# A head's output projection of an mLSTM layer runs inside the next head, with loads reordered around a head's stores

## The chip, the cores and the metric

The kernel runs on one core of a Trainium2 chip. The metric is the device time of one execution in microseconds (us). Before the change it was 3008.89 us, the median of three runs (3006.01, 3008.89 and 3014.58). Engines are named as in the profile: PE is TensorE's matmul side and PEld its weight loads, DVE is VectorE, ACT is ScalarE, POOL is GpSimd, and SP is SyncE, which here issues nearly all DMAs.

## What is computed

One inference step of a two-layer decoder for 1024 prompt tokens and 8 sample tokens, model width 1024. Layer 0 is an mLSTM mixer and a convolutional feed-forward; layer 1 is latent attention and a feed-forward. The change touches the mLSTM mixer of layer 0 alone:

```python
def mlstm_mixer(h, w_in, b_gates, g_head, w_out, state):
    proj = h @ w_in
    q, k, v, o, gates = jnp.split(proj, ...)          # 4 heads: q, k 128 wide, v, o 256 wide
    ...
    hh, new_state = mlstm_chunkwise(...) or mlstm_recurrent(...)
    hh = rms_norm(hh.transpose(0, 2, 1, 3), g_head)
    hh = hh.reshape(bsz, s, vd).astype(h.dtype) * jax.nn.sigmoid(o)
    return hh @ w_out, new_state
# around it: x = x + gt1 * mix, with gt1 from ada_mod(c, w_ada, b_ada, 6)
```

## The kernel before

**Layout.** Activations lie feature-major, so a projection is a product of a stationary 128x128 weight tile with 1032 moving columns (three thirds of 344). Each float32 weight is split into a rounded head and a rest (`w_hi`, `w_lo`), each activation too (`hnh`, `hnl`), and three products are summed: 9 matmuls for one 128x128 tile, 72 for one weight unit of 128x1024, all in the helper `products` (line 630).

**Weight units.** SP loads units of 512 KB in a fixed order into two raw buffers (`load_unit`, line 540). POOL splits them into head and rest (`split_unit`, lines 550 and 555) in ring buffers, and waits ahead of each split until the PE has finished the fill that last used that ring buffer. The PE waits for the split (`w_split`). Beside these, the modulation matrix comes in units of 512 KB as well (`load_ada`, line 569) into two more raw buffers; a head uses twelve of them, two after each of six projections (`pe_ada_units`, line 589), every four units being turned and added to `mod` (`dve_ada_rows`, `pe_ada_turn` at line 611, `dve_ada`). A unit's load waits until the unit two places ahead of it has been used.

**A head** (`head(h)` in `pe_mlstm`, four heads in sequence, the last three in a hardware loop). The PE runs, in this order: projections q, k, v0 and v1 (fills 0 to 3), each followed by two modulation units; transposes of k, v0 and v1 (line 1181) and the products of keys and queries (line 1190); projection o0 with the chunk recurrence of the 1024 prompt tokens woven in (lines 1204 to 1208); projection o1 with the sample tokens' state work woven in (lines 1215 to 1232); transposes of the two halves of h (line 1260); and the output projection `pe_down` (eight fills, two units `UW0` and `UW1` in the new names), whose inputs `o_head` and `o_rest` are made by DVE (lines 1451, 1459) and ACT (line 1333) from the transposed h and the sigmoid of o. DVE adds each of the eight fills to x (`dve_add_down`, lines 685 to 691).

**PSUM.** Fills alternate between two slots of three banks, by the parity of the fill's number. `take` makes the PE wait until the slot's former contents have been read, `fl` waits for a fill to be complete, `ev` for it to be read.

**SP's order in a head** h of 1 to 3 (`sp_mlstm`, lines 1054 to 1062): units q and k, modulation units 0 and 1, then a wait for `head_free` (DVE has finished the head before), the stores of the head's states (1 MB of `C_sample` among them, lines 1029 to 1035), a wait for those stores, the loads of the new head's rows and states (`row_bcast` 1032 KB, `state_s` 1024 KB and two small ones, lines 1021 to 1025), and then unit v0, modulation units 2 and 3, unit v1, and so on. Every DMA issue is in SP's program order, so a wait there holds back all that comes behind.

## Time and profile before

| | before |
|---|---|
| median of three runs | 3008.89 us |
| the profiled execution, its own time | 3011.35 us |
| its span | 3009.2 us |
| PE busy in the span | 2806.4 us (93%) |
| DVE busy | 1460.3 us (49%) |
| POOL busy | 1521.5 us (51%) |
| ACT busy | 550.1 us (18%) |
| share of the DMA engines used by the main queue | 20.3% |
| the four heads of the mLSTM layer | about 85 to 617 us of the span |

The page gives the engines' busy times and the chain of work that ended last, of which the PE holds 87%. The window from 85 to 617 us is the part to which the change belongs; the views used for it are the chain in order of time, the list of waits, the timeline of single engines, the busy time and granted clock of chosen stretches, and the DMA issues with their time to landing.

### The profile page before, as it was taken

The page shows a single profiled execution, that of the slowest core. Times are in us where ns is not written, and L with a number is a line of the kernel's source. Part 1 is how long each engine was busy: PE and PEld are TensorE (multiplying, and loading weights), DVE is VectorE, ACT ScalarE, POOL GpSimd, SP SyncE. Part 2 cuts the span into 40 slices and gives each one's busy share as a digit, 9 for nine tenths or more (in the row PEclk, how much of TensorE's full clock was granted, in tenths as well). Part 3 has the DMA queues.
Part 4 walks back from the last instruction along what each step waited for, and adds up shares of the span by engine and source line. Part 5 has one row for each costly group of instructions (what it writes and reads, how often), then busy time and mean ns, then how long its engine had stood idle before and what let it go on. Part 6 is the DMA issues. An engine that isn't in the chain of part 4 may idle for free.

```text
span 3009.2 us, 42646 instructions
## 1 busy us (share of the span) xinstructions
PE 2806.4 (93%) x16960; PEld 2536.2 (84%) x16960; DVE 1460.3 (49%) x2015; ACT 550.1 (18%) x717; POOL 1521.5 (51%) x1593
## 2 busy tenths in 40 slices
PE   5999999999999999999768999998879999999997
PEld 3888888879999999999756666666659999999996
DVE  3441423364444444444755565665345544444444
ACT  3212021330000000001332323232221010000002
POOL 3433333275555555554644646454136655556554
PEclk9999999999999999999878999999889999999998
DMA  5333323232222222221100000002411111111111
GB/s 214 113 100 112 94 97 112 67 107 83 79 77 70 70 77 70 70 76 43 54 33 15 18 15 25 10 23 70 123 56 50 49 49 48 43 49 43 48 42 66
DMA packets 93752, 199.89 MB, mean 66 GB/s; under 512 B 25210, under 2 KB 52218, under 8 KB 92830
## 3 DMA queue, kind: packets, MB, share of 16 engines
q1 hardware_dynamic: 91026, 196.27, 20.3%
q10 hardware_dynamic: 2640, 2.44, 0.3%
q8 instruction: 58, 0.95, 0.1%
q14 instruction: 28, 0.23, 0.0%
HBM read 188.07 MB, written 10.61 MB: 66 GB/s over the span
## 4 chain that ended last, share of the span: by engine, by line
PE 87%; DVE 6%; SPq 2%; ACT 2%; POOL 1%; issue 1%; DMA 1%; POOLq 0%; DVEq 0%; ACTq 0%
PE ps L630 70%; PE ps L1812 4%; PE ps L1833 3%; PE ps L589 2%; PE ps L1785 1%; PE ps L1764 1%; SPq L2068 1%; PE ps L611 1%; SPq L2065 1%; DVE k_rest L1993 1%; SPq L2066 1%; PE ps L1730 1%; PE ps L1215 1%; DMA ada_raw_start<-in_ada_units 1%; PE ps L1206 0%
## 5 line engine op out<-in xcount | busy, mean ns | idle before, releaser
L550 POOL TENSOR_TENSOR w_hi<-w_raw,ones 128x256 fp32r<-128x256 f32 x684 | 521.4, 794 | 1051.2 <-PE ps L630 938.5
L555 POOL TENSOR_TENSOR w_lo<-w_raw,w_hi 128x256 fp32r<-128x256 f32 x684 | 624.9, 943 | 13.4
L630 PE MATMUL ps<-hn_head_f,w_hi 128*128 128x344 f32 x2112 | 451.5, 322 | 11.5 <-DVE hn_rest_f L782 11.5
L630 PE MATMUL ps<-hn_rest_f,w_hi 128*128 128x344 f32 x2112 | 448.6, 321 | 0.0
L630 PE MATMUL ps<-hn_head_f,w_lo 128*128 128x344 f32 x2112 | 446.2, 320 | 0.0
L630 PEld LDWEIGHTS ps<-hn_head_f,w_hi 128*128 128x128 f32 x2112 | 354.5, 188 | 24.1 <-issue 19.5
L630 PEld LDWEIGHTS ps<-hn_rest_f,w_hi 128*128 128x128 f32 x2112 | 357.3, 189 | 0.0
L630 PEld LDWEIGHTS ps<-hn_head_f,w_lo 128*128 128x128 f32 x2112 | 352.6, 188 | 0.0
L685 DVE SCALAR_TENSOR_TENSOR x<-ps,mod,x 128x688 f32<-128x688 f32 x208 | 194.3, 934 | 312.7 <-PE ps L630 312.7
L630 PE MATMUL ps<-h_head,w_hi 128*128 128x344 f32 x1056 | 226.4, 323 | 7.5 <-DVE h_rest L932 7.5
L630 PE MATMUL ps<-h_head,w_lo 128*128 128x344 f32 x1056 | 226.5, 323 | 0.0
L630 PE MATMUL ps<-h_rest,w_hi 128*128 128x344 f32 x1056 | 224.5, 321 | 0.0
L911 DVE TENSOR_SCALAR norm_buf_f<-a_ext,conv_w_now 128x1024 f32<-128x1024 f32 x44 | 43.9, 998 | 352.4 <-ACT a_ext L982 346.4
L1570 POOL TENSOR_TENSOR p_first<-p_first,p_later 128x896 f32<-128x896 f32 (+6 forms) x112 | 143.1, 1278 | 101.2 <-PE ps L1833 62.2
L630 PEld LDWEIGHTS ps<-h_head,w_hi 128*128 128x128 f32 x1056 | 178.4, 189 | 16.5 <-issue 8.4
L630 PEld LDWEIGHTS ps<-h_head,w_lo 128*128 128x128 f32 x1056 | 179.8, 190 | 0.0
L630 PEld LDWEIGHTS ps<-h_rest,w_hi 128*128 128x128 f32 x1056 | 178.0, 190 | 0.0
L989 ACT ACTIVATE h_head<-h_tmp 128x1032 fp32r<-128x1032 f32 x44 | 46.9, 1066 | 593.1 <-PE ps L630 507.9
L630 PE MATMUL ps<-hn_head_m,w_hi 128*128 128x344 f32 x600 | 139.8, 342 | 12.0 <-DVE hn_rest_m L782 6.7
L2016 DVE TENSOR_REDUCE neg_max<-ps 128x1 f32<-128x1024 f32 (+7 forms) x128 | 92.2, 753 | 83.6 <-PE ps L1787 82.1
L630 PE MATMUL ps<-hn_head_m,w_lo 128*128 128x344 f32 x600 | 131.4, 329 | 0.0
L630 PE MATMUL ps<-hn_rest_m,w_hi 128*128 128x344 f32 x600 | 130.9, 328 | 0.0
(409 smaller groups left out, 4383.7 us busy)
## 6 DMA issues: line engine op xcount, KB each, us to landing
w_raw<-in_w_units SPq DMA_DIRECT2D x187, 512.0 KB, 3.4
ada_raw<-in_ada_units SPq DMA_DIRECT2D x96, 512.0 KB, 4.2
ada_raw_start<-in_ada_units SPq DMA_DIRECT2D x16, 512.0 KB, 15.0
x<-in_x SPq DMA_DIRECT2D x8, 516.0 KB, 6.5
row_bcast<-row_scratch SPq DMA_DIRECT2D x4, 1032.0 KB, 6.0
out_y<-y_tiles SPq DMA_DIRECT2D x8, 516.0 KB, 3.0
state_s<-in_state_C SPq DMA_DIRECT2D x4, 1024.0 KB, 8.2
out_C_sample<-state_s SPq DMA_DIRECT2D x4, 1024.0 KB, 10.3
```

The source lines that it names most:

```text
L550: ins = pool.tensor_tensor(hi[s][:, k:k + 2, :], raw[u % 2][:, k:k + 2, :], ones[:, :].unsqueeze(1).to_broadcast([P, 2, P]), ALU.mult)
L555: ins = pool.tensor_tensor(lo[s][:, k:k + 2, :], raw[u % 2][:, k:k + 2, :], hi[s][:, k:k + 2, :].bitcast(F32), ALU.subtract)
L589: mm = nc.tensor.matmul(ps[q:q + 32, bank, :], sc[:, kt * NC9:kt * NC9 + 32], w[:, 4 * k:4 * k + 4, :].rearrange("p q c -> p (q c)"), star ...
L611: mm = pe.matmul(ps[:, bank, k * NC9:(k + 1) * NC9], ada_rows[g >= G_FF - 1][:, bank - 6, k * P:(k + 1) * P], sel[:, :], start=True, stop= ...
L630: mm = nc.tensor.matmul(out(c), w, v[:, a:b], start=(first and p_ == 0), stop=(last and p_ == 2))
L685: dve.scalar_tensor_tensor(x[:, m, 0:2 * CH].rearrange("p (c n) -> p c n", n=CH), v[:, 0:2, :], g, x[:, m, 0:2 * CH].rearrange("p (c n) -> ...
L911: S_dve.done(dve.tensor_scalar(cv[:, 0:SEQ], a[:, 2:2 + SEQ], w(2), w(3), ALU.mult, ALU.add))
L989: act.activation(F["hh"][:, f, :], F["htmp"][:, f, :], ACT.Copy).then_inc(hh_ready, 1)
L1570: pool.tensor_tensor(p0[:, j * P:SEQ], p0[:, j * P:SEQ], probabilities(N, h, j), ALU.add)\
L1812: pe.matmul(ring_slot(step, n, c), a[e][r, tk], b[e][r, q0 + c:q0 + c + n], start=(p_ == 0), stop=(p_ == 2 and c > 0))
L1833: mm = pe.matmul(ps[HALF[half], 6 + e, (t0 // 2) * P:512], N["v"][:, j, c:c + 64], tiles[:, t0 - j::2, :], start=(j == 0), stop=(j == NCK ...
L2016: dve.tensor_reduce(N["nm"][:, h % 2, qt:qt + 1], ring_slot(step, (qt + 1) * P), AX.X, ALU.max, negate=True).then_inc(ring_free[F % 3], 1)
```

## The change

Five things are edited together.

- **The output projection of head h** no longer runs at the end of head h but inside head h+1, after its v1 projection and ahead of its transposes; that of the last head runs behind the loop (`o_down`). DVE's `dve_add_down` moves with it. Fills are renumbered (`K_DOWN` to `K_HS`), and their slots follow.
- **Buffers** are laid out anew so that the projection's inputs survive until then: `o_head` lies over `h_tokens`, `o_rest` over `p_m` and `wk`, and a fifth weight buffer over `decay` and `qw` takes the q unit. ACT therefore evacuates q only after `o_rest` is written, and writes `o_head` only after both halves of h are transposed.
- **Units** are loaded and split in a new order: q, k, `UW1`, v0, v1, `UW0`, o0, o1. POOL splits q, k and `UW1` behind the chunks and o0 of the head before, and v0 behind its samples.
- **SP** issues the loads of q, two modulation units, k, `UW1`, v0, modulation units 0 and 1, and v1 ahead of the wait for `head_free`; the head's stores, the wait for them and the head's loads follow, then modulation units 2 and 3, `UW0` and the rest.
- **The end of a head**: the first half of h is transposed into the slot that projection o1 leaves (`K_HS` = 20, with the parity of 18), the second into the slot of the samples; before it was the other way round. DVE copies the last modulation rows ahead of the reciprocal that frees the samples' slot, and the PE turns them right behind the transposes.

Pure renamings of fill numbers (for example `T(7)` to `T(K_QK)`) are left out here.

```diff
 U_HEAD, UPH = 1, 8
-U_FF0 = U_HEAD + HEADS * UPH
+U_LOOP = U_HEAD - 2
+UQ, UK, UW1, UV0, UV1, UW0, UO0, UO1 = range(UPH)
+U_LAST = U_LOOP + HEADS * UPH
+U_FF0 = U_LAST + 2
 FF_UNITS = 3 * NF
 U_DKV = U_FF0 + FF_UNITS
...
-T_N1 = T_HEAD + HEADS * TPH
+K_DOWN, K_TURN, K_QK, K_O0, K_CHUNK, K_O1, K_SAMP, K_HS = 4, 12, 15, 16, 17, 18, 19, 20
+T_LOOP = T_HEAD - KT
+T_LAST = T_LOOP + HEADS * TPH
+T_N1 = T_LAST + KT
...
-    dm, p_ = R("decay", [P, NCK, P]), R("p_m", [P, SEQ])
-    wk, qw = R("wk", [P, NCK, P]), R("qw", [P, SEQ])
-    R.at = o_pair
-    oh, ol = R("o_head", [P, 2, NT], F32R), R("o_rest", [P, 2, NT], F32R)
+    dm, qw = R("decay", [P, NCK, P]), R("qw", [P, SEQ])
+    o_late = R.at
+    p_, wk = R("p_m", [P, SEQ]), R("wk", [P, NCK, P])
+    R.at = o_late
+    ol = R("o_rest", [P, 2, NT], F32R)
+    R.at = o_pair + 16512
     o_hs = R.at
+    oh = Region(o_hs)("o_head", [P, 2, NT], F32R)
     hs = R("h_tokens", [P, NCK, DV + 1])
...
-    R = Region(o_va)
+    R = Region(o_hs + 8256)
     hi.append(R("w_hi3", [P, KT, P], F32R))
     lo.append(R("w_lo3", [P, KT, P], F32R))
     assert R.at <= o_bc
+    R = Region(o_pair)
+    hi.append(R("w_hi4", [P, KT, P], F32R))
+    lo.append(R("w_lo4", [P, KT, P], F32R))
+    assert R.at <= o_late
...
-        if u < U_FF0:
-            return [0, 1, 0, 1, 0, 0, 1, 0, 3][0 if u == U_GATES else 1 + (u - U_HEAD) % UPH]
-        return (u - U_FF0) % 3
+        if u < U_LOOP + UPH:
+            return [0, 1, 0, 1, 0, 0, 1][u]
+        if u < U_LAST:
+            return [4, 0, 3, 1, 0, 1, 0, 1][(u - U_LOOP) % UPH]
...
-        if isinstance(h, int) and h == 0:
-            return lambda k: T_HEAD + k - (k < 3)
-        return lambda k: T_HEAD + k
+        if isinstance(h, int):
+            return lambda k: T_HEAD + k - (k < 3) if k < K_DOWN else T_LOOP + k
+        return lambda k: T_LOOP + k
+
+    def head_unit(h, k):
+
+        if isinstance(h, int):
+            return U_HEAD + {UQ: 0, UK: 1, UV0: 2, UV1: 3, UO0: 4, UO1: 5}[k], 0
+        return U_LOOP + k, UPH
 
...
+        def unit(h, k):
+            load_unit(U_LOOP + k, h, UPH, at={UQ: 2, UK: 2, UW1: -1, UV0: 1, UV1: 1, UW0: -5, UO0: 0, UO1: 0}[k])
...
         head_loads(0)
-        rest_of_head(0, range(4, 7))
-        units(0, [7])
+        for k in range(2):
+            load_unit(U_HEAD + 4 + k)
+            ada(0, 3 + k)
         with sp.Fori(1, HEADS) as h:
-            units(h, range(2))
-            ada(h, range(2))
+            unit(h, UQ)
+            for k in range(2):
+                load_ada(4 * G_HEAD - 2 + k, h, 4 * GPH)
+            unit(h, UK)
+            unit(h, UW1)
+            unit(h, UV0)
+            ada(h, 0)
+            unit(h, UV1)
             sp.wait_ge(head_free, h)
             head_outs(h - 1)
             sp.wait_ge(head_out, 64 * h)
             head_loads(h)
-            rest_of_head(h, range(2, 7))
-            units(h, [7])
+            ada(h, 1)
+            for j, k in enumerate((UW0, UO0, UO1)):
+                unit(h, k)
+                ada(h, 2 + j)
+        for k in range(2):
+            load_unit(U_LAST + k)
+        for k in range(2):
+            load_ada(4 * G_HEAD + 4 * GPH * HEADS - 2 + k)
...
+        first = head_fill(0)
+        for u, k in ((2, 0), (3, 1), (4, 3), (5, 2)):
+            split_unit(U_HEAD + u, 0, 0, first(k), 0)
+        used = {UQ: K_CHUNK - TPH, UK: K_O0 - TPH, UW1: K_CHUNK - TPH, UV0: K_SAMP - TPH, UV1: 1, UW0: 2, UO0: 3,
+                UO1: K_DOWN + KT - 1}
+        with nc.gpsimd.Fori(1, HEADS) as h:
+            for k in range(UPH):
+                split_unit(U_LOOP + k, h, UPH, T_LOOP + used[k], TPH)
+        split_unit(U_LAST, 0, 0, T_LAST - TPH + K_O0, 0)
+        split_unit(U_LAST + 1, 0, 0, T_LAST - TPH + K_CHUNK, 0)
...
+            if not isinstance(h, int):
+                o_down([U_LOOP + UW0, U_LOOP + UW1], h, UPH, T(K_DOWN), TPH)
+
...
             pe.wait_ge(hs_ready, 1 + h)
             for j in range(2):
-                take(T(13 - j), h, TPH)
+                k = K_HS + j
+                take(T(k), h, TPH)
                 for c in range(NCK):
-                    mm = pe.transpose(flat(T(13 - j), P, c * P), hs[:, c, j * P:(j + 1) * P], ident[:, :])
+                    mm = pe.transpose(flat(T(k), P, c * P), hs[:, c, j * P:(j + 1) * P], ident[:, :])
                 mm.then_inc(full, 1)
-            pe_down([U_HEAD + 6, U_HEAD + 7], h, UPH, T(14), TPH,
-                    [(M["oh"][:, j, :], M["ol"][:, j, :]) for j in range(2)],
-                    lambda j: pe.wait_ge(hho_ready, 1 + j + 2 * h))
             pe_ada_turn(G_HEAD + 2, 6, h, GPH)
+
+        def o_down(us, h, per, T, tper):
+
+            pe_down(us, h, per, T, tper, [(M["oh"][:, j, :], M["ol"][:, j, :]) for j in range(2)],
+                    lambda j: pe.wait_ge(hho_ready, j - 1 + 2 * h))
 
         head(0)
         with pe.Fori(1, HEADS) as h:
             head(h)
+        o_down([U_LAST, U_LAST + 1], HEADS, 0, T_LAST, 0)
+
 
     def act_mlstm(M):
         act = nc.scalar
@@ -1280,6 +1316,8 @@
                 fl(act, T(k), h, TPH)
...
+            if not isinstance(h, int):
+                act.wait_ge(hho_ready, 2 * h)
...
                 act.wait_ge(of_ready, j + 1 + 2 * h)
+                if j == 0:
+                    fl(act, T(K_HS + 1), h, TPH)
                 act.activation(M["oh"][:, j, :], M["of"][:, j, :], ACT.Copy).then_inc(oh_ready, 1)
...
+            ev(dve, T(0), h, TPH)
...
+            if not isinstance(h, int):
+                dve_add_down(T(K_DOWN), h, TPH, GT1, M["tmp"])
+            S.done(dve.memset(M["va"][:, :, DV:DV + 1], 1.0))
...
+            dve_ada_rows(G_HEAD + 2, 6, h, GPH)
             dve.wait_ge(samp_dev, 1 + h)
-            dve.reciprocal(sd[:, 1, :], M["sv"][:, 1, :]).then_inc(free[T(11) % 2], 1)
-
-            ev(dve, T(11), h, TPH)
...
-                of, T2 = M["of"], T(13 - j)
-                ev(dve, T(8 + 2 * j), h, TPH)
+                of, T2 = M["of"], T(K_HS + j)
...
-            dve_ada_rows(G_HEAD + 2, 6, h, GPH)
             dve.sem_inc(head_free, 1)
-            dve.wait_ge(a_free, G_HEAD + 2 + h * GPH)
-            dve_add_down(T(14), h, TPH, GT1, M["tmp"])
             dve_ada(G_HEAD + 2, 6, h, GPH)
+            dve.wait_ge(a_free, G_HEAD + GPH + h * GPH)
 
         head(0)
         with S.loop(1, HEADS, M["dve_per"]) as h:
             head(h)
```

## Rows read from the trace of the kernel before

**Rows 1.** The chain in order of time: start us, length us, what.

```profile
187.43 25.17 PE ps L630 x144
...
324.26 24.62 PE ps L630 x144
348.88 0.79 PE ps L611 x8
349.67 11.43 PE ps L630 x72
361.10 1.00 PE ps L589 x8
362.10 11.54 PE ps L630 x72
...
460.54 25.06 PE ps L630 x144
...
688.59 22.82 PE ps L630 x144
```

**Rows 2.** Stretches: length, busy time per engine, granted clock, DMA share, GB/s.

```profile
317.99:349.52 31.53, 27.22 (x172) 26.98 (x169) 17.18 (x28) 2.47 (x3) 5.29 (x8) 0.95 0.69 156
181.32:213.40 32.08, 27.93 (x173) 27.73 (x170) 17.36 (x28) 2.47 (x3) 5.44 (x8) 0.89 0.64 153
454.27:486.39 32.12, 27.82 (x173) 27.58 (x170) 17.32 (x28) 2.48 (x3) 5.45 (x9) 0.89 0.60 152
...
400.47:408.08 7.61, 5.65 (x54) 5.40 (x50) 3.95 (x5) 6.93 (x18) 7.45 (x12) 1.00 0.62 207
```

**Rows 3.** Waits of the PE, heads only: us in total, times, longest.

```profile
PE ps L630 <- DVE o_rest L1459: 16.5, 4, 4.3
PE ps L1181 <- ACT wk L1295: 7.4, 4, 2.0
```

**Rows 4.** Timeline, end of the second head: start us, length us, engine, line.

```profile
317.30 1.03 ACT L1330 ACTIVATE norm_buf_m<-ps 128x1032 f32<-128x1032 f32 x1
...
317.99 1.97 PE L1260 MATMUL ps<-ident,h_tokens 128*128 128x128 f32 x16
...
319.12 1.28 DVE L1451 SCALAR_TENSOR_TENSOR norm_buf_m<-ps,g_head_now,norm_buf_m 128x1024 f32<-128x1024 f32 x1 [2.00 <-PE ps L1260]
```

**Rows 5.** Timeline of SP's DMA issues, between the second and third head.

```profile
324.25 0.35 SPq L1029 DMA_DIRECT2D out_C_prompt<-state_p  x1
...
336.82 0.35 SPq L1021 DMA_DIRECT2D row_bcast<-row_scratch  x1
...
339.10 0.50 SPq L540 DMA_DIRECT2D w_raw<-in_w_units  x1
```

**Rows 6.** DMAs issued from 336 to 341 us: KB each, us to landing.

```profile
w_raw<-in_w_units SPq DMA_DIRECT2D x1, 512.0 KB, 8.6
```

**Rows 7.** Modulation units loaded with an empty queue, at 318 us.

```profile
DMA to landing us min/median/max: 3.6/3.9/4.3
```

**Rows 8.** Granted clock (the figure after POOL) behind two idle stretches of the PE.

```profile
324.30:328.00 3.70, 3.70 (x16) 3.70 (x17) 1.65 (x2) 0.00 (x0) 0.00 (x0) 0.63 0.62 173
...
596.70:600.00 3.30, 3.26 (x20) 3.26 (x21) 1.85 (x3) 0.00 (x0) 0.00 (x0) 1.00 0.89 201
```

**Rows 9.** Timeline: DVE beside a busy POOL, then DVE and PE without it.

```profile
373.72 2.83 POOL L550 TENSOR_TENSOR w_hi<-w_raw,ones 128x256 fp32r<-128x256 f32 x4 [5.81 <-PE ps L630]
...
375.27 0.60 DVE L1367 TENSOR_TENSOR n_s<-n_s,kiw 128x8 f32<-128x8 f32 x1
...
447.04 0.17 DVE L1428 COPY s_den<-ps 128x8 f32<-128x8 f32 x1 [1.04 <-PE ps L1225]
...
448.09 0.18 DVE L1435 TENSOR_TENSOR s_sq<-s_h 128x16 f32<-128x16 f32 x1
...
451.12 0.71 PE L1232 MATMUL ps<-s_sq,ones 128*128 128x8 f32 x4
```

**Rows 10.** Timeline of DVE: the last fill of an output projection is read.

```profile
350.24 0.15 DVE L691 TENSOR_TENSOR x_samples_add<-ps,mod 128x8 f32<-128x8 f32 x1
```

129 lines of the change are left out of this document (59 added, 70 removed).

## The prediction

> **What bounds the kernel now.** I read the chain in order of time first. In the mLSTM layer it is one engine, the PE, working through a fixed order, and what a change can bring there is the time in which the PE stands still or runs at the lower clock. The list of waits then says where it stands still: 16.5 us in four waits of the output projection for DVE's `o_rest`, and 7.4 us in four waits of the transposes for ACT's `wk` [rows 3]. The reader should see that only the first is large. Next I took stretches from the first transpose of h in one head to the first matmul of the next head's q projection. The three last 31.53, 32.08 and 32.12 us, together 95.73 us [rows 2]. In each lie 2 us of transposes [rows 4], the wait, the output projection and one turn of modulation rows (0.79 us) [rows 1]. The projection itself took 25.17, 24.62 and 25.06 us, where the same number of matmuls, 144, takes 22.82 us in the feed-forward [rows 1]. The difference is the clock: behind the wait the granted clock over 3.7 us was 0.63 of full speed, so part of it ran at 1.2 GHz instead of 2.4; yet behind the last head's wait, of nearly the same length, it stayed at 1.00 [rows 8]. A wait of this size costs itself and, more often than not, some 2 us behind it.
>
> **The end of a head, three times.** The projection moves away and q of the next head follows the transposes and the turn. What must be ready for q is its slot. The first half of h now goes into the slot of projection o1, which ACT's sigmoid frees at 318.33 (317.30 + 1.03), where the transposes now start at 317.99 [rows 4]: 0.35 us later. Half of 1.97 us of transposes later DVE can read it, but it has first to copy modulation rows and do a few small ones; it starts, I estimate, near 319.9 instead of 319.12 and takes 1.28 us [rows 4], so the slot is free near 321.3. The second half and the turn (0.79) end at about the same time. So q starts 3.35 us behind the old start of the transposes. Old: 95.73. New: 3 x (3.35 + 22.82) = 78.5 us, with the projection at the full clock, as it now follows v1 without a pause. **Saved: 17.2 us.** The inputs are ready tens of us before they are used, so nothing takes the place of that wait. At the last head, where nothing follows, the wait stays; the turn (0.79 us) moves into it and the transposes start 0.35 us later: saved 0.4 us.
>
> **Ahead of the transposes of k and v, three times.** From the last modulation matmuls to the start of o0 it took 7.61 us [rows 2], of which nearly 2 were the wait for `wk`, itself held up by ACT's evacuation of v1, a table load and the exponential. The output projection now hides those. But the second transpose needs the slot of the projection's last fill, which DVE finishes at 350.40 (350.24 + 0.15), 1.5 us after the projection's end at 348.88 [rows 10, 1], and the first transpose covers 1 us of it; the third again waits for `wk`, the product behind for `v_aug`. These three short waits come to about 1.7 us in place of the old 2.0 [rows 3]: 7.3 us instead of 7.61, saved 0.3 each, 0.9 us. Bounds: 0 if the slots only change the name of the wait, 2 x 3 = 6 us if nothing of it is left.
>
> **What SP's order does to the PE.** This is the term that decides. Modulation units 2 and 3 are needed when k's projection ends. Their loads still stand behind the wait for `head_free`, the stores, the wait for the stores and the head's loads. Before, 25 us of output projection lay between `head_free` and q; now q starts before `head_free` comes (old: 324.25 - 317.99 = 6.3 us behind the first transpose; new q: 3.35). In the second head's times: the stores are issued at 324.25, the head's loads from 336.82, and the first load behind these at 339.10 [rows 5]; this one, 512 KB behind 2 MB, needed 8.6 us to land [rows 6]. The next load in that place is now modulation unit 2. With `head_free` 0.35 us later it lands at 339.10 + 0.35 + 8.6 = 348.05. Unit 3 follows by its bytes: 2.5 MB landed in the 10.9 us from 336.82 to 347.7, so 512 KB take 2.2 us, and it is there at 350.25; its two pairs of matmuls take 0.5 (half of 1.00 [rows 1]), end 350.75. The PE: q at 317.99 + 3.35 = 321.34, and from the start of q to the end of k's projection 362.10 + 11.54 - 349.67 = 23.97 us [rows 1], so k ends at 345.3 and the modulation matmuls would end at 346.3. **Stall: 4.4 us a head, 13.2 us for three.** Everything behind these matmuls on the PE (v0, v1, the projection, the chunks) is pushed back by it, as the PE has one order. From below it is bounded by nothing lost, if the loads come as with an empty queue (3.6 to 4.3 us [rows 7]) and the stores are quicker; from above by about 6 us, if both loads crawl beside the states. I take 4.4, as the row of 8.6 us is for exactly this place in the queue. The stall comes in two pieces, about 2.7 and 1.7 us; behind such pauses the clock fell at some and not at others [rows 8]. At 2 us a fall, and half of them, I add 1.0 us a head: 3.0 us.
>
> The DMA page of the Trainium skill ("DMA: Bandwidth & Descriptors", section "Queues, rings and completion order") has each DMA engine consume its ring in order, which speaks against this order of loads: a small load cannot pass the states in front of it. By that rule the 13.2 us stand; the 8.6 us of the trace agree, against 3.9 with an empty queue. If requests could pass each other, the sum would be some 16 us lower.
>
> **What moves with the loads.** The head's rows and states land at about 346, 25 us into q and k, and DVE's decay, `qw` and `prod` come after. None is used before the turn behind v1 or the chunks, some 30 us on: nothing. v1's unit and modulation units 0 and 1 are loaded before `head_free` and land in time. `UW0` is split behind v0, o0 behind v1, o1 behind the projection, each with 6 us of POOL work and 12 us or more until its use: nothing. ACT's evacuation of q waits for `o_rest`, ready some 6 us before q is complete: nothing. The stores and the feed-forward's first loads at the end are as before.
>
> **POOL beside the samples.** Three splits (q, k, `UW1`, about 17 us) now run behind the chunks while DVE does 13 small operations for the samples and the tokens' scales. One with two SBUF inputs took 0.60 us beside a busy POOL and such ones take 0.18 without [rows 9]: 0.43 more. The cover: DVE idles 1.04 us ahead of the second chain, whose end at 448.27 is 2.85 us before the PE wants it at 451.12 [rows 9]. If 8 of 13 are held, 3.4 us, the cover of 3.9 holds; if all, 5.6 - 3.9 = 1.7 us. I take 0.5 a head for three heads (the last has one split less there): 1.5 us; from below it is nothing, as a busier POOL can't help.
>
> **Sum.** Saved 17.2 + 0.4 + 0.9 = 18.5; lost 13.2 + 3.0 + 1.5 = 17.7. Net 0.8 us less than the profiled execution's 3011.35: 3010.5. The median of the three runs is 2.5 us lower than that execution, so the forecast for a median is **3008.1 us**. About 0.3% (9.0 us: 2999.9 to 3017.9) is what a measurement of this kernel can tell from no change.
>
> **Rivals.**
> - *The loads come in time.* Stores and loads are quicker than in the old trace because nothing else wants the queue, and k's modulation matmuls don't wait. For it: the queue is used to a fifth, and a load alone lands in 3.9 us [rows 7]. Against it: SP can't issue before the stores have landed, and from the first store to the head's loads went 12.6 us [rows 5]. Then 16.2 us of loss go: 3008.1 - 16.2 = 2991.9. Chance 0.22.
> - *POOL's splits slow the samples' chain.* All 13 operations are held (1.7 us beyond the cover), the long multiplication of `h_tokens` is stretched by half (1.1 us), and the PE, now waiting ahead of the squares, loses another 2.1 us to the clock: 4.9 us a head, 14.7 in three, in place of the 1.5 taken: 3021.3. It decides from 3.8 us a head on. For it: 0.60 against 0.18 us [rows 9]. Against: the cover. Chance 0.18.
> - *The projection's wait only changes place:* the q projection waits as long for its slot as the output projection did for its input. Then 3 x 4 us of the saving go, and with the stall it is 3020. `o_rest` isn't on q's path, only one read of 1.28 us is, so 0.02.
>
> The GpSimd page of the skill ("GPSIMD Engine Reference", the table ahead of "Terminology") says that GpSimd shares its SBUF interfaces with VectorE and contends with VectorE instructions that have two SBUF inputs. It is the second rival's mechanism, and about eight of the thirteen are of that kind; the trace agrees with 0.60 us.
>
> **How the numbers follow.** The forecast, saving and stall cancelling, has 0.58 and a range of its own of 3000 to 3017 (stall 2 to 6 us a head, clock 0 to 2). The first rival is all faster, the other two slower: faster 0.22, same 0.58, slower 0.20. The range reaches to both: 2991 to 3020.
>
> **What would show it.** Right: the PE's wait for `o_rest` once instead of four times; a new wait of modulation matmuls for `ada_raw` of about 2.7 and 1.7 us behind k's projection in heads two to four, and a load of `ada_raw` with 8 us or more to landing; output projections of 22.8 us in the loop; q 3.3 us behind the first transpose of h; o0 7.3 us behind the projection. Wrong: no wait on `ada_raw`, then the time is near 2992; or squares (line 1232) waiting for `s_sq`, then it is over 3010. The forecast hangs most on when the stores have landed.

## The result, and the profile after

The changed kernel took 3023.87 us (median of 11 runs, 3017.64 to 3032.49), the kernel before 3011.59 us on the same chip (11 runs, 3006.01 to 3019.83): a ratio of 1.0042 with a 95% interval of 1.0033 to 1.0051. It is slower, by 12.3 us (0.4%), and 3.9 us above the top of the range. The profiled execution took 3026.16 us with a span of 3024.2 us.

The page of the changed kernel, its engines and its instruction queue:

```profile
span 3024.2 us, 42667 instructions
...
PE 2815.3 (93%) x16960; PEld 2545.0 (84%) x16960; DVE 1462.0 (48%) x2015; ACT 550.8 (18%) x717; POOL 1527.3 (51%) x1593
...
q8 instruction: 76, 1.25, 0.2%
```

The PE executes the same 16960 matmuls, but is busy for 8.9 us more than before (2806.4): the same matmuls ran more often at the lower clock. The rest of the added span is standing still. The queue that brings instructions moved 76 packets; in the page of before these were 58.

The waits of the PE from 60 to 680 us (us in total, times, longest) answer to [rows 3]:

```profile
PE ps L645 <- issue: 13.1, 4, 3.9
PE ps L604 <- DMA ada_raw<-in_ada_units: 7.7, 3, 4.0
...
PE ps L645 <- DVE o_rest L1503: 3.3, 1, 3.3
PE ps L1210 <- ACT wk L1333: 3.2, 4, 1.5
...
PE ps L1210 <- DVE x_samples_add L706: 2.1, 3, 0.7
PE ps L645 <- DVE hn_rest_f L797: 2.0, 5, 0.9
PE ps L1292 <- ACT norm_buf_m L1368: 1.7, 4, 0.4
...
PE ps L645 <- DVE norm_buf_m L1495: 0.8, 1, 0.8
```

The wait for `o_rest` is there once instead of four times, as intended, and the modulation's wait for `ada_raw` has appeared. What the prediction doesn't have is the first line: 13.1 us in four pieces in which the PE waited for nothing that the profile shows.

The PE's timeline (start us, length us, engine, line), first at the entry to the second head, which is no jump in the code, then at the two jumps back of the PE's hardware loop. It answers to [rows 4]:

```profile
180.39 1.94 PE L1292 MATMUL ps<-ident,h_tokens 128*128 128x128 f32 x16 [0.42 <-ACT norm_buf_m L1368]
182.16 0.96 PE L626 MATMUL ps<-ada_select,ada_rows_m 128*128 128x9 f32 x8
183.92 0.74 PE L645 MATMUL ps<-hn_head_m,w_hi 128*128 128x344 f32 x3 [0.81 <-DVE norm_buf_m L1495]
...
323.34 1.94 PE L1292 MATMUL ps<-ident,h_tokens 128*128 128x128 f32 x16 [0.42 <-ACT norm_buf_m L1368]
325.11 0.96 PE L626 MATMUL ps<-ada_select,ada_rows_m 128*128 128x9 f32 x8
329.89 0.42 PE L645 MATMUL ps<-hn_head_m,w_hi 128*128 128x344 f32 x1 [3.82 <-issue]
333.18 0.94 PE L645 MATMUL ps<-hn_head_m,w_hi 128*128 128x344 f32 x2 [2.87 <-issue]
...
473.58 0.65 PE L645 MATMUL ps<-hn_head_m,w_hi 128*128 128x344 f32 x1 [3.87 <-issue]
476.79 0.94 PE L645 MATMUL ps<-hn_head_m,w_hi 128*128 128x344 f32 x2 [2.57 <-issue]
```

At the entry by straight code, q follows 3.53 us behind the first transpose of h (183.92 - 180.39; predicted 3.35) and waits 0.81 us for its slot. At the jumps one matmul comes, and then another pause: 3.82 + 2.87 = 6.7 us and 3.87 + 2.57 = 6.4 us. In the kernel before the same jump lay behind the output projection and cost nothing: the turn of modulation rows ends and q begins at 349.67 [rows 1].

The DMA view of the changed kernel from 324 to 334 us (packets, MB, share of the 16 engines) has, among 969 packets:

```profile
q8 instruction: 2, 0.03, 1.5%
```

The same view from 350 to 600 us, while the loop runs its later turns, separates the two kernels. In the kernel before its list of queues has one line, that of the data:

```profile
q1 hardware_dynamic: 8790, 22.31, 28.2%
```

In the changed kernel the same list has the queue of instructions too:

```profile
q8 instruction: 15, 0.25, 0.4%
```

So in the kernel before the PE's two jumps back (349.7 and 486.4 us) were free with nothing fetched behind them: from 337 to 600 us it has no packet of instructions at all. In the changed kernel 15 packets of 16 KB come in the 250 us. A turn holds the same 808 matmuls in both. In their first turns the old loop drew 6 packets (213.4 to 349.7 us) and the new one 7 (183.9 to 326.1 us): about the same code, lying otherwise in pieces of 16 KB. That this is why it isn't kept any more is a reading; no run moved the loop's start to test it.

Now the loads. SP's issues behind the first head, what landed of those from 202 to 206 us (KB each, us to landing), and the PE that waits, answering to [rows 5] and [rows 6]:

```profile
187.37 0.38 SPq L1050 DMA_DIRECT2D out_C_prompt<-state_p  x1
...
199.80 0.35 SPq L1042 DMA_DIRECT2D row_bcast<-row_scratch  x1
...
202.37 2.04 SPq L584 DMA_DIRECT2D ada_raw<-in_ada_units  x2
...
ada_raw<-in_ada_units SPq DMA_DIRECT2D x2, 512.0 KB, 10.0
...
212.05 3.17 PE L604 MATMUL ps<-ada_raw,silu_c 128*32 128x512 f32 x8 [3.97 <-DMA ada_raw<-in_ada_units]
```

The stall is where it was expected, 3.97 us and a second piece inside the 3.17 us that eight matmuls of 1.0 us now take. In the third and fourth heads no such wait is left: the PE had already lost the time at its jump, and the loads came in under it.

The output projection in the loop, from the chain in order of time, answers to [rows 1]; the stretch from the transposes of k to o0 answers to the last of [rows 2] (length, busy time of PE, PEld, DVE, ACT, POOL, granted clock, DMA share, GB/s):

```profile
242.20 22.87 PE ps L645 x144
```

```profile
264.91:272.02 7.11, 5.84 (x52) 5.35 (x50) 5.51 (x9) 5.34 (x16) 5.60 (x8) 1.00 0.01 2
```

Both are as predicted: 22.87 us for 22.82, and 7.1 us for 7.3. One view is left, on which the prediction laid no weight: the four stretches from the first matmul of the sample tokens' rows (line 1215, now 1244) to the first transpose of h. First the kernel before, then the changed one:

```profile
158.87:181.32 22.45, 22.45 (x126) 20.15 (x126) 8.76 (x27) 3.31 (x6) 6.38 (x10) 0.85 0.18 60
297.07:317.99 20.92, 20.91 (x126) 18.62 (x126) 8.76 (x27) 3.27 (x6) 6.46 (x10) 0.92 0.20 69
...
570.08:590.99 20.91, 20.91 (x126) 18.61 (x126) 8.76 (x27) 3.26 (x6) 5.62 (x8) 0.92 0.04 16
```

```profile
157.45:180.39 22.94, 22.52 (x126) 20.18 (x126) 11.02 (x24) 3.66 (x6) 18.55 (x24) 0.85 0.17 61
297.26:323.34 26.08, 25.66 (x126) 23.32 (x126) 10.24 (x24) 3.61 (x6) 18.48 (x24) 0.74 0.16 57
...
584.38:610.47 26.09, 25.65 (x126) 23.31 (x126) 8.32 (x24) 3.62 (x6) 5.50 (x8) 0.74 0.00 1
```

The same 126 matmuls take 20.91 us at a granted clock of 0.92 before and 25.65 us at 0.74 after; 20.91 x 0.92 = 19.2 and 25.65 x 0.74 = 19.0 are the same work. The PE doesn't wait for anyone here but 0.42 us for the sigmoid (0.35 predicted). Over the four heads that is 16.0 us (101.2 - 85.2), 1.7 us of it those waits and 14.3 us clock.

### The profile page after: what moved, and what is told of

The parts are those of the page before. It is cut to its first block, busy times and chain, and to the rows that moved or that the text cites. A ratio compares the mean times of both kernels' runs of the same rounds, so it can differ in the third digit from the quotient of the medians.

```text
span 3024.2 us, 42667 instructions
## 1 busy us (share of the span) xinstructions
PE 2815.3 (93%) x16960; PEld 2545.0 (84%) x16960; DVE 1462.0 (48%) x2015; ACT 550.8 (18%) x717; POOL 1527.3 (51%) x1593
## 4 chain that ended last, share of the span: by engine, by line
PE 81%; DVE 6%; issue 4%; POOL 3%; SPq 2%; DMA 2%; ACT 2%; POOLq 0%; DVEq 0%; ACTq 0%
PE ps L645 66%; PE ps L1855 4%; PE ps L1876 3%; PE ps L604 1%; PE ps L1828 1%; POOL w_hi L563 1%; POOL w_lo L568 1%; PE ps L1807 1%; SPq L2108 1%; DVE norm_buf_f L792 1%; DVE k_rest L2036 1%; DVE neg_max L2059 1%; PE ps L626 1%; PE ps L1773 1%; SPq L2109 1%
## 5 line engine op out<-in xcount | busy, mean ns | idle before, releaser
L645 PE MATMUL ps<-hn_head_m,w_hi 128*128 128x344 f32 x600 | 148.3, 358 | 27.0 <-issue 13.1
L645 PEld LDWEIGHTS ps<-hn_head_m,w_hi 128*128 128x128 f32 x600 | 109.7, 206 | 43.1 <-issue 34.5
```

Of the source, the lines that this page charges most:

```text
L645: mm = nc.tensor.matmul(out(c), w, v[:, a:b], start=(first and p_ == 0), stop=(last and p_ == 2))
```

## The experiments

In the following, S-H is that stretch from the samples' rows to the transposes of h (four a kernel), and H-T is the way from the transposes of h to the transposes of k in the next head (three a kernel; it holds q to v1, and the output projection on one side or the other). Both are differences of starts in the PE's timeline. In the trace of before H-T is 82.88 + 82.48 + 82.94 = 248.3 us, in that of the changed kernel 84.52 + 85.19 + 85.07 = 254.8 us. The pause at the jump and the late loads both lie in H-T.

### The jump back taken away

```diff
         head(0)
-        with pe.Fori(1, HEADS) as h:
+        for h in range(1, HEADS):
             head(h)
```

(and, so that heads 1 to 3 run the same code as in the loop, `isinstance(h, int)` becomes `isinstance(h, int) and h == 0`.)

> The changed kernel with the PE's loop over heads 1 to 3 written out, so that the PE has no jump back; the other engines keep their loops, and the work is the same. Theory A (the PE's jump back from the end of a head to the q projection now stands behind waits, so the fetch of the instructions behind it is no longer covered; in the trace of the changed kernel the PE stands still 6.7 and 6.4 us there, with releaser issue): both pauses go, about 13 us, and the slow clock behind them, some 3 us; but q then starts early enough in heads 2 and 3 for the modulation units to be late as in head 1, about 4 us each. Net 6 to 10 us less than the changed kernel, 3014 to 3018. Theory B (the pauses come from DVE freeing q's slot late, or from the weight split): the pauses stay, no change. Theory C (my prediction: only late modulation units cost): no change.

Measured: 3015.53 us (12 runs), ratio 1.0025 (1.0013 to 1.0036). Its list of waits:

```profile
PE ps L604 <- DMA ada_raw<-in_ada_units: 17.6, 5, 5.2
```

No line with "issue" is left: the pause was the jump. But H-T is 253.4 us, hardly less, because now all three heads wait for the modulation. In the PE's timeline these waits are 4.99, 3.36 + 0.24 and 5.16 us, together 13.75 us; the rest of the 17.6 is in the feed-forward. Behind each, the eight modulation matmuls take 3.2 us from the first's start to the last's end where they took 1.07, as the second unit lands some 1.3 us behind the first and the clock is low; so they end 19.9 us late in three heads. The prediction had 13.2 for the stall and 3.0 for the clock.

The same edit made in the kernel before, as the control:

> Control: the kernel before with the PE's loop over heads 1 to 3 written out in the same way. Theory A: the jump back of the kernel before stands behind 144 matmuls with no wait between them, which cover the fetch; its trace shows no pause at q. So nothing to gain: within 3 us of the kernel before. If the loop costs something everywhere (register waits, longer issue), it gains 5 us or more here as well.

Measured: 3010.76 us (12 runs), ratio 1.000 (0.9989 to 1.001). In the kernel before the jump costs nothing. Written out, that kernel draws 12 packets of instructions from 350 to 600 us where the loop drew none, at no loss, and over the whole execution 71 where there were 58: the queue brings the PE's code. The control doesn't tell what made the jump free, the projection ahead of it (its theory) or that nothing had to be fetched.

### The late loads taken away

```diff
             sp.wait_ge(head_out, 64 * h)
+            ada(h, 1)
             head_loads(h)
-            ada(h, 1)
```

> The changed kernel with one line moved: modulation units 2 and 3 of a head are issued ahead of the loads of the head's rows and states (2 MB) instead of behind them. Prediction's mechanism (units 2 and 3 land too late behind k's projection): the wait of 4.0 and then 2.1 us in head 1, and the 1.6 us of the other two heads, go: 6 to 8 us less than the changed kernel. Theory A alone: the same pauses of 6.5 us at the two jumps back stay, so it stays above the kernel before by some 5 us.

Measured: 3015.89 us (11 runs), ratio 1.0018 (1.0009 to 1.0027). The waits for `ada_raw` are gone from the heads. H-T is 78.03 us at the first, straight entry and 85.34 and 85.59 us at the two jumps. So a jump costs 7.4 us (85.4 - 78.0; 8.1 against the 77.3 us of a head in the mended kernel, below), about 6.5 us of pause and the rest clock, and here nothing else is late.

### Both

> Both edits: the PE's loop written out and modulation units 2 and 3 issued ahead of the head's rows and states. If theory A and late loads together are the whole loss: 13 us of pauses, 3 us of clock and 6 to 8 us of waits go, 3023.9 - 23 = about 3001, and so some 10 us faster than the kernel before. If a third loss lies elsewhere (the clock beside the samples' work, where the changed kernel's trace shows 5 us more in two heads), it is only 3001 to 3010 and that stretch stays 50 us instead of 46.

Measured: 2996.3 us (6 runs), ratio 0.9953 (0.9938 to 0.9967). H-T, by stretches of its trace:

```profile
183.67:261.61 77.94, 77.05 (x497) 72.50 (x497) 23.68 (x50) 8.60 (x8) 21.19 (x31) 1.00 0.50 144
319.98:397.31 77.33, 76.44 (x496) 72.36 (x497) 23.32 (x50) 8.60 (x8) 21.20 (x31) 1.00 0.50 145
451.35:528.70 77.35, 76.47 (x496) 72.39 (x497) 23.32 (x50) 8.60 (x8) 21.15 (x31) 1.00 0.51 145
```

The clock is at 1.00 throughout and the PE stands still for 0.9 us a head. H-T is 232.6 us, 15.7 less than before (17.2 predicted). Each mending alone leaves H-T at 253.4 or 249.0, both together bring it down by 22 us: the two losses lie over each other, each hiding the other. Whether the mended kernel beats the one before on other chips too stands further below.

### The hardware loop kept, its jump moved

With the loads as in the doubly mended kernel, the loop stays, but a turn of it now begins with the middle of a head and ends with the next head's output projection:

```diff
         head(0)
-        with pe.Fori(1, HEADS) as h:
-            head(h)
+        rest(0)
+        head(1)
+        with pe.Fori(1, HEADS - 1) as h:
+            rest(h)
+            head(h + 1)
+        rest(HEADS - 1)
         o_down([U_LAST, U_LAST + 1], HEADS, 0, T_LAST, 0)
```

(`head` is cut behind the output projection, and its second part is `rest`.)

> The PE keeps its hardware loop, but it is turned round so that the jump back stands behind the output projection (144 matmuls with no semaphore wait of weight between them) instead of ahead of the q projection; modulation units 2 and 3 ahead of the head's rows and states, as in the fourth run. Theory A (an uncovered fetch behind the jump): no pause of 6.5 us anywhere, as in the run with the loop written out: 2996 within 4 us. If instead the loop as such costs 6.5 us a turn in this kernel (registers, waits computed from the loop's index), the pauses stay, only at another place: about 3009.

Measured: 3003.58 us (7 runs), ratio 0.9976 (0.9965 to 0.9987). The 6.5 us are gone, and H-T is 232.9 us, as with the heads written out. The loop has one jump back here, and code is fetched behind it as before: two packets of instructions from 395 to 400 us. What is left is one short pause, ahead of the transposes of k:

```profile
398.22 1.96 PE L1212 MATMUL ps<-ident,norm_buf_m 128*128 128x128 f32 x16 [0.85 <-issue]
```

and that H-T is 78.31 us where the other two are 77.34 and 77.29. So it is not the loop as such: where code has to be fetched, the jump costs 7.4 us behind 2.7 us of transposes and a turn, and 1.0 us behind 23 us of matmuls, in one trace.

### The splits beside the samples moved away

In the doubly mended kernel, POOL splits k and `UW1` behind the samples:

```diff
-        used = {UQ: K_CHUNK - TPH, UK: K_O0 - TPH, UW1: K_CHUNK - TPH, UV0: K_SAMP - TPH, ...
+        used = {UQ: K_CHUNK - TPH, UK: K_SAMP - TPH, UW1: K_SAMP - TPH, UV0: K_SAMP - TPH, ...
```

> The fourth run's kernel with POOL's splits of k and UW1 put behind the samples (fill K_SAMP) instead of beside them; q's split stays. The prediction's rival (POOL's splits slow DVE's small operations beside the samples): that stretch of the PE, from the first row matmuls of the samples to the transposes of h, gets shorter by 1 to 5 us a head and the time falls by 4 us or more against the fourth run. Clock theory (that stretch was 26.1 instead of 20.9 us in most heads only because TensorE's granted clock fell in it, which depends on where in time it falls): the PE waits for none of these operations, so within 4 us of the fourth run, and the stretch is anywhere from 19.4 to 26.1 us.

Measured: 3006.89 us (12 runs), ratio 0.9992 (0.9979 to 1.0005). S-H comes to 95.0 us against 93.8, so POOL's work on these two units isn't what slows that stretch (q's split stays beside it). The changed kernel's own rows say it as well: in its last head POOL is busy for 5.50 us instead of 18.5, and S-H is the same 26.09 us. The edit itself costs: H-T is 244.8 us instead of 232.6, and there are waits for `ada_raw` of 9.9 us in seven pieces. That later splits, which free the raw buffers later, hold back SP's loads is the likely way, not followed in the trace.

### Is it the place in time?

Twelve extra matmuls of 1.9 us ahead of v0 in the first head alone, in the kernel before and in the doubly mended one (they write sums that the fill then overwrites), to shift all that comes behind:

```diff
+        for _ in range(again):
+            for c, (a, b) in enumerate(THIRDS):
+                pe.matmul(slot(T)[:, c, :], hi[s][:, 0, :], xh[:, 0, a:b], start=True, stop=True)
```

> The kernel before with twelve more matmuls (1.9 us of the PE, at the full clock) once, ahead of head 0's first value projection; they are overwritten. Clock theory: the stretch from the samples' first row matmuls to the transposes of h, 22.4, 20.9, 20.9, 20.9 us in the kernel before, takes other values between 19.4 and 26.1 us, because it now falls elsewhere against whatever sets the clock; the time moves by more than the 1.9 us added, up to 20 us more. If the stretch is the same 20.9 us: the changed kernel's 26.1 us come from the change's own operations, and the time is 1.9 us above the kernel before.

> The fourth run's kernel with the same twelve matmuls once ahead of head 0's first value projection. Clock theory: the stretches of 26.1, 26.1, 21.8 and 19.9 us of the fourth run take other values between 19.4 and 26.1, so the time may even fall although work is added: 2990 to 3005. Without it: 2996.3 + 1.9 = 2998, with the same four values.

Measured: 3009.05 us, ratio 0.9992 (0.9983 to 1.0001), S-H 20.91, 20.91, 20.92 and 20.90 us; and 3000.71 us, ratio 0.9964 (0.9952 to 0.9977), S-H 21.41, 22.94, 22.96 and 24.55 us. Without the added matmuls the first of the old order's stretches took 22.45 us, and 22.44 in the control; with them it takes 20.91. The same in each of the four heads of the kernel before:

> The kernel before, with 12 extra matmuls of one weight tile ahead of the v0 projection in each of the four heads (1.9 us at the full clock; they write sums that the fill then overwrites, so the result stays). Nothing of the order of the work changes, but every head is 1.9 us longer, so the stretch with the sample tokens comes at another distance from the one before it. Theory A (the clock of the sample stretch goes by when it comes): the stretch, 20.9 us in each later head of the kernel before, now scatters between 19.4 and 26.1 us as in the changed orders, and the time is 7.6 us plus up to 10 us over the kernel before, up to about 3028. Theory B (it goes by which work lies ahead of it and beside it): the stretch stays at 20.9 us in the later heads and the time is 3011 + 7.6 = 3018.7 us.

Measured: 3020.16 us (5 runs), ratio 1.0033 (1.002 to 1.0046), 8.9 us over before where the added work is 7.6. Its stretches:

```profile
160.97:181.91 20.94, 20.94 (x126) 18.64 (x126) 8.77 (x27) 3.32 (x6) 6.38 (x10) 0.92 0.19 62
...
580.66:601.57 20.91, 20.91 (x125) 18.61 (x125) 8.77 (x27) 3.27 (x6) 5.62 (x8) 0.92 0.05 20
```

All four are 20.9 us, the first again in place of 22.4. This doesn't show that the place in time has no part: in the old order's thirteen stretches of 20.9 us the clock first falls 13.6 to 14.9 us behind the start, so these kernels moved the falls against the stretch by no more than 1.3 us, and where they moved them by more, in the first head, the length changed.

What sorts the stretches of all these traces is the granted clock of their first 6 us. Here are those of the first two in the kernel before (22.45 and 20.92 us), of the second in the changed kernel (26.08), of the first in the shifted mended kernel, and that last stretch as a whole:

```profile
158.87:164.87 6.00, 6.00 (x24) 5.48 (x25) 1.66 (x4) 0.84 (x2) 4.22 (x7) 0.72 0.41 136
297.07:303.07 6.00, 6.00 (x31) 5.14 (x32) 1.66 (x4) 0.79 (x2) 3.91 (x6) 1.00 0.42 150
297.26:303.26 6.00, 6.00 (x24) 5.48 (x25) 1.66 (x4) 0.79 (x2) 5.92 (x9) 0.72 0.30 100
159.05:165.05 6.00, 6.00 (x31) 5.14 (x32) 1.66 (x4) 0.84 (x2) 5.92 (x9) 1.00 0.32 111
159.05:180.46 21.41, 20.98 (x126) 18.65 (x126) 11.32 (x24) 3.67 (x6) 18.65 (x24) 0.92 0.20 72
```

The 21.41 us at 0.92, in the new order and with POOL busy for 18.65 us, stand beside 20.92 us at 0.92 in the old order: 0.49 us more, 0.43 of them the wait for the sigmoid. At the same clock the new order costs this stretch hardly anything else. But in the old order 14 of 16 stretches have the full clock in their first 6 us, in the new order 13 of 44 (eleven traces, those without the edits of the next two sections). Then the changed kernel again:

> The changed kernel once more, one look. If the lower clock in the sample stretches belongs to the kernel, these again take 22.9 us in head 0 and 26.1 us in each of the three later heads. If it goes by chance from execution to execution, at least one of the four differs by over 1 us. The pauses of 6.5 us at the two jumps back must be there again either way.

Measured: 3018.88 us in one execution. The pauses at the jumps are there (12.3 us in the list of waits), but S-H is 23.05, 22.97, 22.94 and 26.10 us:

```profile
436.75:459.69 22.94, 22.50 (x125) 20.16 (x126) 11.02 (x24) 3.62 (x6) 18.55 (x24) 0.85 0.19 63
576.91:603.01 26.10, 25.67 (x126) 23.33 (x126) 8.32 (x24) 3.62 (x6) 5.52 (x8) 0.74 0.00 1
```

A stretch that was 26.1 us at 0.74 in one execution is 22.9 us at 0.85 in another, with the same work on every engine.

### The slots put back

In the doubly mended kernel, the two halves of h take each other's slots, on the PE and on DVE:

```diff
-                k = K_HS + j
+                k = K_HS + 1 - j
```

> The changed kernel with both mendings (the PE's heads written out, second modulation pair ahead of the states), and with one part of the change undone: the first half of h goes again into the slot of the samples, the second into that of the o1 projection. Theory: the slot is no small thing once q follows directly. The h transposes start some 0.4 us earlier a head, but the q projection needs the slot that now holds the second half of h, which DVE has read about 1.3 + 0.7 us later than the first: q waits some 2 us in three heads, net 4 to 5 us more: about 3001 us, against 2996.3 us for the same kernel without the undoing. Rival (slot order is worth nothing): 2996 us. By the list of waits the q products wait 2 us longer for DVE's reading of the second half than the 0.9 us that they wait now.

Measured: 3013.2 us (12 runs), ratio 1.0011 (1.0002 to 1.0021). Its waits:

```profile
PE ps L645 <- DVE norm_buf_m L1495: 7.0, 3, 2.3
...
PE ps L1292 <- DVE s_den L1484: 4.2, 4, 1.0
```

q waits 2.3 us a head where it waited 0.9. The transposes of h don't start earlier but later, as they now wait 1.0 us for DVE's reciprocal, in front of which the change has put a copy of modulation rows. H-T is 240.9 us, 8.6 us more than the 232.3 of the mended kernel's traces, and S-H 99.1 us. So the swap of slots is worth more than was expected of it: 8.6 us in H-T where 4 to 5 were. Of these 4.3 us are q's wait (7.0 instead of 2.7), and the rest goes with the clock, 0.98 in H-T where it was 1.00.

### A pause put back

The kernel before stood still for 2 us ahead of the transposes of k [rows 3]. In the doubly mended kernel ACT writes `wk` twice, so that the PE pauses there again; the same is done to the changed kernel.

```diff
-            for c in range(NCK):
+            for n in range(2 * NCK):
+                c = n % NCK
+                if n == NCK:
+                    A.sync()
                 ins = act.activation(M["wk"][:, c, :], flat(T(K_TURN), P, c * P), ACT.Copy,
```

> The changed kernel with both mendings (the PE's heads written out, second modulation pair ahead of the states), and ACT writes the eight pieces of wk twice, with the same values: 2.2 us more of ACT in each head, so that the PE stands still some 2.7 us (0.5 now) between the transposes of k and v, as it did for 2.0 us ahead of them in the kernel before. Theory (that pause is what kept the clock of the sample stretch in step): the stretch takes 20.9 us in the later heads, 83 to 85 us in four, instead of 93.8, and the added waiting of 4 x 2.2 = 8.8 us is paid back: 2994 to 2998 us. Rival (the pause has nothing to do with it): the stretch scatters from 19.4 to 26.1 us as before and the time is 2996 + 8.8 = 3005 us.

> The doubly mended kernel again, one look. Its sample stretches were 26.08, 26.10, 21.76 and 19.88 us. If they belong to the kernel they come out within 0.1 us; if they go by chance from execution to execution, at least two differ by over 1 us. The time is near 2996 us.

> The changed kernel itself, unmended, with the same doubling of ACT's writes of wk. Theory of the pause: sample stretches of 20.9 us in the later heads instead of 22.9 to 26.1, so 6 to 15 us less against 8.8 us of added waiting: 3012 to 3025 us with stretches of 84 us in sum. Rival: stretches of 22.9 to 26.1 us again, time 3022 + 8.8 = 3031 us.

Measured: 3012.03 us (12 runs), ratio 1.001 (0.9997 to 1.0023), S-H 21.43, 24.54, 21.41 and 24.55 us; 3006.17 us in one execution, S-H 23.04, 26.08, 21.77 and 21.39 us, with H-T at 232.1 us; and 3029.98 us (4 runs), ratio 1.0068 (1.0054 to 1.0083), S-H 21.42, 21.43, 21.37 and 24.55 us. The pause costs its 8.8 us in the mended kernel and doesn't bring 20.9 us back for good, so as a cure it falls. That in its two traces five of eight stretches stand at 21.4 us, which is 20.9 and the sigmoid's 0.42, is suggestive; two traces don't settle it.

### The mended kernel timed again

> The doubly mended kernel, timed beside the changed kernel and the kernel before on one chip. If the two mendings are worth what the first runs showed, it is at a ratio of 0.995 to the kernel before (2996 us) with its interval below 1. If the single execution of 3006 us is the rule, the ratio is 0.998 to 1.000. By the traces, the heads take 453.6 and 455.7 us from the first k transposes to the last h transposes, against 461.5 to 464.6 in the kernel before, which speaks for 0.997.

> The changed kernel on the same chip: 1.004 of the kernel before (1.0033 to 1.0051 in the first runs), so 3022 to 3025 us where that takes 3011. The difference to the doubly mended kernel is then 17 to 28 us.

Measured on one chip: 3004.28 us (9 runs), ratio 0.9978 (0.9968 to 0.9988), and 3021.01 us (6 runs), ratio 1.003 (1.0017 to 1.0042). The mended kernel is faster than the one before on both chips, by 6.6 and 14.8 us, but it was not alike on the two: 0.9953 and 0.9978, with intervals that don't meet. On this chip the two mendings are worth 16.7 us. Its S-H in this trace was 99.7 us in all, its H-T 232.1 us.

## Why the prediction was wrong

Put together, in us of the means of three traces each (before: its own, the control with the loop written out, the one shifted once; changed and mended: the three each that stand above):

| | before | changed | mended |
|---|---|---|---|
| ahead of the first transposes of k | 126.6 | 124.8 | 126.3 |
| H-T, three | 247.5 | 254.2 | 232.3 |
| transposes of k to the samples, four | 131.0 | 129.5 | 129.3 |
| S-H, four | 84.2 | 98.1 | 95.3 |
| behind the last of them | 2417.8 | 2413.8 | 2416.9 |
| span | 3007.1 | 3020.3 | 3000.0 |

**The saving: right.** 17.2 + 0.9 us were predicted. With both losses mended, H-T and the way from the transposes of k to the samples give 15.2 + 1.7 = 16.9 us. q's 3.35 us measured 3.53, the projection's 22.82 us 22.87, and 7.3 us ahead of o0 were 7.1.

**The late modulation loads: right in kind, too small in size.** 13.2 us of stall and 3.0 us of clock were predicted, 16.2 us. In the trace in which nothing hides them, the modulation matmuls end 19.9 us late, and H-T is 253.4 us against 232.3 without the stall, 21.1 us. That the PE's idle time there, 13.75 us, comes so near to the 13.2 is luck: it is nearly all the wait for unit 2, 4.5 us a head where 2.7 were taken, while unit 3 landed only 1.3 us behind it, where 2.2 were taken. Reckoned as the prediction did, to unit 3's landing and 0.5 us for its matmuls, the stall is 15.5 us in three heads. The clock's share was taken too small as well, 3.0 us where 5.6 remain: in all three heads the matmuls behind unit 3's landing took 2.0 us instead of 0.5.

**The first step that failed is "nothing takes the place of that wait".** What took its place is a pause at the PE's jump back, behind which code now has to be fetched. The prediction costed the matmuls, the slots and the inputs of q, but not the jump, which in the trace of before was free [rows 1]. Two things changed there: the output projection no longer lies ahead of the jump, and the loop's code is fetched anew in each turn, where before no packet of instructions came from 350 to 600 us. By the runs either alone makes the jump cheap again: with the projection ahead of it and code to fetch 1.0 us is left (one trace), and in the kernel before there was nothing to fetch. As the changed kernel has it, the jump costs 7.4 to 8.1 us, twice. This didn't simply add up: it lies over the late loads in two of three heads, so H-T is 21.9 us longer than in the mended kernel with both causes at work, 21.1 us with the loads alone and 16.7 us (249.0 - 232.3) with the jumps alone. By H-T the changed kernel is 6.7 us worse than before, where the prediction's terms for it (-17.2 + 13.2 + 3.0) give -1.0.

The runtime page of the Trainium skill ("Runtime: NRT & Kernel Launch", section "Instruction fetch mechanics") says that a taken branch to code that isn't held makes the engine fetch it by DMA before it can go on. The trace agrees, with two packets of the instruction queue and 6.4 to 6.7 us of pause at each jump. It agrees too in that the kernel before, whose loop drew no packets in its later turns, had no pause. The page doesn't say what hides a fetch; the run with the jump behind the output projection, with 0.85 us of pause, does.

**The second step that failed is the term for the samples' stretch.** The prediction took 0.5 us there in each of three heads, 1.5 us in all, for DVE's small operations beside POOL, and nothing for the clock. DVE was slower, as told in the timeline of the changed kernel (the last of these rows was 2.29 us before):

```profile
307.73 0.65 DVE L1456 TENSOR_TENSOR h_den<-h_den,cols_head 128x8 f32<-128x8 f32 x1
...
309.11 0.65 DVE L1460 TENSOR_TENSOR h_var<-h_var 128x8 f32<-128x8 f32 x1
...
310.60 2.77 DVE L1464 TENSOR_TENSOR h_tokens<-h_tokens,h_den 128x2048 f32<-128x2048 f32 x1
```

The cover held, and no wait of the squares came. What the stretch lost is clock. Over all traces in the old order it is 20.9 us in 13 of 16 stretches (the others 19.40, 22.44 and 22.45; sum 336, mean 21.0); in the eleven traces in the new order without the added pause or the slots swapped back it takes values some 1.5 us apart from 19.9 to 26.1 us, mean 23.7 (sum 1043 of 44). That is 2.7 us a head, 0.42 of it the sigmoid's wait, and with four heads over 9 us of clock. In the table S-H is 13.9 us longer, as much as the whole difference of the spans, 13.2 us; H-T's 6.7 us are offset by 1.5 us at the transposes and by 1.8 and 4.0 us ahead and behind, where traces of one kernel differ by up to 7 us (2413.6 and 2421.1 behind, in the mended one). The 0.4 us of the last head can't be read out of that.

**What of it is open.** Shown is that it is the clock and not the work (20.92 and 21.41 us in the two orders at the same 0.92), that it varies from execution to execution of one kernel, that POOL's splits aren't its cause, and that no mending of the two waits removes it. What makes the clock fall early in 31 of 44 stretches of the new order and in 2 of 16 of the old isn't shown. One reading is that it is the order of work. The other is that it is where the stretch falls in time, which the change moves in every head; for it speaks that 1.9 us of matmuls ahead of it took the old order's first stretch from 22.4 to 20.9 us in two kernels. Then part of the 13.9 us is chance of placement and no property of the change. Not tried was to shift the changed kernel in small steps with several traces of each, the new order with the old layout of buffers, or the output projection alone moved back. The TensorE page of the Trainium skill ("TensorE: Matmul & The Clock Gate", "Part 1: The HAM clock gate") has the clock's monitor run freely, so that the same kernel meets it otherwise from run to run. The three traces of the changed kernel agree (101.2, 95.1 and 98.1 us). The old order, 20.9 us in 13 of 16, looks steadier than that, but it too was seen only with falls within 1.3 us of each other in those thirteen.

**The rivals.** The one that the loads come in time didn't come true by itself; made true by hand, together with the jump, it gives 2996 to 3004 us where 2991.9 was worked out. The one of POOL's splits gave 3021.3 us, near the result, and is wrong all the same: its sign would have been in waits of the squares, and there is none. The projection's wait did not merely change place: 0.8 us.

**The range.** 3020 us was its top, from a rival that priced one loss a head. Two losses outside the terms, the jump and the samples' clock, both act on one side, and nothing in the range stood for them. The forecast's own range was also set loosely: a stall of 2 to 6 us a head and a clock of 0 to 2 give 2998 to 3016, not 3000 to 3017. And of the 15.8 us between forecast and result 2.7 lie in the level that was started from: 2.5 us were taken off for a median of three runs of 3008.89 us, where the median of eleven is 3011.59.

## What to carry to other kernels

Before work is moved in a loop, look at the instruction queue over a later turn: a jump back that is free in the trace can be free because nothing is fetched behind it, and an edit that leaves the loop as long as it was can end that. Where code is fetched in each turn, let long matmul work stand right ahead of the jump. Two losses in a row on one engine can hide each other, so mend both before judging either. Where an order is changed, compare the granted clock of stretches whose work it leaves alone, over several executions.

## What was not expected of the hardware

- A jump back of the PE behind 2.7 us of transposes and a turn cost 6.4 to 6.7 us in two pieces, one matmul coming through between them, and some 0.9 us more at the lower clock; behind an output projection of 23 us, with code fetched as well, 0.85 us of pause was left.
- A loop of 808 matmuls a turn drew no packet of instructions in its later turns in the kernel before and its two variants with extra matmuls, and 15 packets of 16 KB from 350 to 600 us in the changed kernel, with the same 808 matmuls.
- A stretch of 126 matmuls on which nothing waits but 0.42 us took between 19.9 and 26.1 us in the new order by the granted clock alone (1.00 to 0.74), in one kernel 22.9 and 26.1 us in the same head of two executions. 1.9 us of matmuls put ahead of it in the old order took the first head's from 22.4 to 20.9 us.
- Two modulation units of 512 KB behind 2 MB of rows and states landed 10.0 us after their issue (8.2 in another execution); moved ahead of them, the PE no longer waited for them.
